# Projection front of a hybrid decoder layer: convolution taps begun inside the projection loop, narrow matmuls placed in row and column groups

### Which function is being tuned?

```python
D_MODEL, SEQ, DEPTH = 2048, 256, 1
D_CONV, CONV_WIDTH = 512, 31
GLA_HEADS, GLA_DK, GLA_DV, GLA_RANK, GLA_CHUNK = 4, 128, 256, 16, 64
FOX_HEADS = 4
N_GROUPS, EXPERTS_PER_GROUP, D_EXPERT = 4, 8, 512

h = rmsnorm(x, norm1_g)
(c_a, c_g, g_q, g_k, g_v, g_g, g_low, f_q, f_k, f_v, f_f) = split(h @ w_in)   # g_low 16 columns, f_f 4
u = c_a * sigmoid(c_g)
y = causal_depthwise_conv(u, conv_w) + conv_b            # 31 taps, then layer norm and silu
...
kv = einsum('bhncd,bhnce->bhnde', k_end, vh)             # GLA: one state for each chunk of 64 tokens
state[n] = decay[n] * state[n - 1] + kv[n]
o = att @ vh + q_dec @ state[n - 1]
...
x = x + concatenate([y_conv, y_gla, y_fox]) @ w_out
t = rmsnorm(x, norm2_g)
g_logits = t @ wg + bg                                   # 4 columns: top 1 group
e_logits = t @ we + be                                   # 32 columns: top 2 experts of the group
x = x + sum over chosen experts of gate * swiglu_expert(t)
out = rmsnorm(x, final_norm_g)
```

### Which lines change?

Five things are changed, all ahead of the expert loop.

1. The transposes of the vectors and taps move from behind the sixth chunk to the start of the loop's second round. Sigmoid and product of the convolution follow the fourth chunk, and ten taps are done inside the projection loop, so that fewer stand between the later steps.
2. The small projection writes four column groups of 32 (one for every fourth block of rows) at once instead of one group of 48. VectorE copies the four parts, and one matmul with a 0/1 matrix adds them up, behind the first eight matmuls of the next half.
3. The first GLA state matmuls are chunks 0 and 1 of all heads, which lie in rows 0 to 63 and 64 to 127, written to different banks; chunk 2 follows later. Before, it was chunks 0 and 2, and chunk 1 later.
4. The GLA outputs go by token half and then by kind: four full-array matmuls, then those of the states, instead of head by head.
5. The router's matmuls alternate between column groups 0 and 64. ScalarE and VectorE copy one each (VectorE ahead of its scaling of normed rows), and a matmul with a 0/1 matrix turns and adds them.

```diff
@@ ScalarE @@
             for j in range(1, T_HALVES + 2):
                 split_hi(j)
+                if j == 9:
+                    act.wait_ge(proj_read, 4 * CC)
+                    nc.scalar.activation(conv_y, conv_y, ACT.Sigmoid).then_inc(sig_made, 1)
...
-            act.wait_ge(small_done, 1)
+            act.wait_ge(small_parted, 1)
             nc.scalar.activation(x_lo[1][:, :, :], x_lo[0][:, :, :].bitcast(F32), ACT.Copy).then_inc(x_lo_moved, 1)
-            act.wait_ge(proj_read, 6 * CC)
-            nc.scalar.activation(conv_y, conv_y, ACT.Sigmoid).then_inc(sig_made, 1)
...
-                act.wait_ge(gla_o_done, TT * (h + 1))
+                act.wait_ge(gla_o_done, H + h + 1)
@@ VectorE @@
             for m in range(T_HALVES // 2):
                 split_lo(2 * m + 2)
                 if m == 0:
                     dve.wait_ge(r_copied, 1)
+                elif m == 3:
+                    dve.wait_ge(rows_turned, 1)
+                    V.tensor_copy(vecT[:, :], bank[3][:, 0:NVEC])
+                    V.tensor_copy(tapT[:, :], bank[3][:, P:P + TAPS * CC]).then_inc(vecs_made, 1)
+                elif m > 3:
+                    conv(2)
                 for c in range(CC):
                     if c == CC - 1:
                         dve.wait_ge(w_free[(2 * m + 1) % 3], (2 * m + 1) // 3 + 1)
                     else:
                         dve.wait_ge(proj_done, m * (CC - 1) + c + 1)
                     at_t = (m % 3 * 2 + m // 3) * CC + c
                     V.tensor_tensor(projT[:, at_t * T:(at_t + 1) * T], bank[4 + c][:, 0:T], r_spread[:, :],
                                     ALU.mult).then_inc(proj_read, 1)
                 if 2 * m + 3 <= T_HALVES:
                     split_lo(2 * m + 3)
+                if m == 3:
+                    dve.wait_ge(sig_made, 1)
+                    link(V.tensor_tensor(conv_u, conv_u, conv_y, ALU.mult))
+                    dve.wait_ge(vecs_made, 1)
+                if m >= 3:
+                    conv(2)
-            dve.wait_ge(rows_turned, 1)
-            V.tensor_copy(vecT[:, :], bank[3][:, 0:NVEC])
-            V.tensor_copy(tapT[:, :], bank[3][:, P:P + TAPS * CC]).then_inc(vecs_made, 1)
+            dve.wait_ge(small_parted, 1)
+            V.tensor_copy(small_parts, bank[3][:, 0:T]).then_inc(small_copied, 1)
             dve.wait_ge(small_done, 1)
...
-            dve.wait_ge(sig_made, 1)
-            link(V.tensor_tensor(conv_u, conv_u, conv_y, ALU.mult))
             conv(3)
...
-            conv(2)
+            conv(1)
...
-            conv(5)
+            conv(3)
...
-            conv(3)
+            conv(2)
...
-            conv(5)
+            conv(4)
...
-            conv(5)
+            conv(4)
...
             for h in range(H):
-                dve.wait_ge(kv_done, h + 1)
-                V.tensor_copy(state(h, 0), bank[4 + h][:, 0:DV])
-                V.tensor_copy(state(h, 2), bank[4 + h][:, DV:2 * DV]).then_inc(state_made, 1)
+                dve.wait_ge(kv_done, 1)
+                a, cols = 4 + h // 2 * 2, slice(h % 2 * DV, h % 2 * DV + DV)
+                link(V.tensor_copy(state(h, 0), bank[a][:, cols]))
+                V.scalar_tensor_tensor(state(h, 1), state(h, 0), decay[:, NCH * h + 1:NCH * h + 2],
+                                       bank[a + 1][:, cols], ALU.mult, ALU.add).then_inc(state_made, 1)
...
             V.reciprocal(r2, rt2).then_inc(h2_made, 1)
+            dve.wait_ge(arena_cleared, 1)
+            dve.wait_ge(logitsT_done, 1)
+            V.tensor_copy(logitsT[64:64 + NG + NE, :], bank[3][64:64 + NG + NE, 0:T]).then_inc(logitsT_made, 1)
             dve.wait_ge(h2_made, 1)
             V.tensor_scalar(mixT[:, 8:16, :].rearrange("p a b -> p (a b)"), y[:, 1, :], r2[:, 1:2], None,
                             ALU.mult).then_inc(h2_made, 1)
@@ TensorE @@
                             with pe.If(i > 0):
+                                pe.wait_ge(params_in, 16 * 12)
+                                pe.wait_ge(r_copied, 1)
+                                nc.tensor.transpose(bank[3][:, 0:NVEC], vec_rows, ident[0:NVEC, 0:NVEC])
+                                nc.tensor.transpose(bank[3][:, P:P + TAPS * CC], tap_rows,
+                                                    ident[0:TAPS * CC, 0:TAPS * CC]).then_inc(rows_turned, 1)
...
             pe.wait_ge(vecs_made, 1)
             for k in range(KD):
-                ins = mm(bank[3][0:48, 0:T], w_small[:, k, :], hT[:, k, :], start=(k == 0), stop=(k == KD - 1))
-            ins.then_inc(small_done, 1)
+                ins = mm(bank[3][32 * (k % 4):32 * (k % 4) + 32, 0:T], w_small[:, k, :], hT[:, k, :], start=(k < 4),
+                         stop=(k >= KD - 4), skip_group_check=True)
+            ins.then_inc(small_parted, 1)
...
+            def sum_small():
+                pe.wait_ge(small_sum_made, 1)
+                pe.wait_ge(small_copied, 1)
+                mm(bank[3][0:48, T:2 * T], small_sum, small_parts, start=True, stop=True).then_inc(small_done, 1)
+
+            tokens(sum_small)
...
             for h in range(H):
-                pe.wait_ge(kend_made, h + 1)
-                kv(h, 0, bank[4 + h][:, 0:DV])
-                kv(h, 2, bank[4 + h][:, DV:2 * DV]).then_inc(kv_done, 1)
+                pe.wait_ge(kend_made, h // 2 * 2 + 2)
+                for n in range(2):
+                    ins = kv(h, n, bank[4 + h // 2 * 2 + n][:, h % 2 * DV:h % 2 * DV + DV])
+            ins.then_inc(kv_done, 1)
             tokens()
+            pe.wait_ge(state_made, H)
             for h in range(H):
-                pe.wait_ge(state_made, h + 1)
-                kv(h, 1, bank[4 + h][:, 0:DV]).then_inc(kv_done, 1)
+                kv(h, 2, bank[4 + h][:, 0:DV]).then_inc(kv_done, 1)
             tokens()
-            for h in range(H):
-                pe.wait_ge(state_made, H + h + 1)
-                for t in range(TT):
+            for t in range(TT):
+                for h in range(H):
+                    pe.wait_ge(state_made, H + h + 1)
+                    mm(bank[4 + h][:, t * DV:(t + 1) * DV], att[:, h, t * P:(t + 1) * P],
+                       gla_v[:, t, h * DV:(h + 1) * DV], start=True, stop=False, skip_group_check=True)
+                for h in range(H):
+                    for n in range(max(2 * t, 1), 2 * t + 2):
...
             def route(c):
                 pe.wait_ge(x1T_made, TT * (c + 1))
                 for k in range(4 * c, 4 * c + 4):
-                    ins = mm(bank[3][0:NG + NE, 0:T], wr[:, k, :], x1T[:, k, :], start=(k == 0), stop=(k == KD - 1))
+                    rows = slice(64 * (k % 2), 64 * (k % 2) + NG + NE)
+                    ins = mm(bank[3][rows, 0:T], wr[:, k, :], x1T[:, k, :], start=(k < 2), stop=(k >= KD - 2),
+                             skip_group_check=True)
...
-            pe.wait_ge(logitsT_made, 1)
+            pe.wait_ge(arena_cleared, 1)
+            pe.wait_ge(logitsT_made, 2)
             for t in range(TT):
-                ins = nc.tensor.transpose(bank[3][:, 64 * t:64 * t + NG + NE], logitsT[0:NG + NE, t * P:(t + 1) * P],
-                                          ident[0:NG + NE, 0:NG + NE])
+                ins = mm(bank[3][:, 64 * t:64 * t + NG + NE], logitsT[0:64 + NG + NE, t * P:(t + 1) * P],
+                         logit_sum[0:64 + NG + NE, :], start=True, stop=True)
```

More of the change, by code:

```diff
@@ L154, in hybrid_layer @@
         count_i = g_flat[:, 2 * P:2 * P + T].bitcast(I32)
-        w_small = gla_v_flat[:, 0:KD * 48].rearrange("p (k c) -> p k c", k=KD)
+        w_small = gla_v_flat[:, 0:KD * 32].rearrange("p (k c) -> p k c", k=KD)
+        small_sum = gla_v_flat[:, KD * 32:KD * 32 + 48]
+        small_parts = g_flat[:, 2 * P + T:2 * P + 2 * T]
         w2 = gla_v_flat[:, 768:768 + GLA_KEY]
@@ L240, in hybrid_layer @@
         vecs_made = sem("vecs_made")
+        small_sum_made = sem("small_sum_made")
+        small_parted = sem("small_parted")
+        small_copied = sem("small_copied")
         small_done = sem("small_done")
@@ L397, in hybrid_layer @@
         ids_i = rcarve(1)[0:NE].bitcast(I32)
+        logit_sum = rcarve(NG + NE)
         marks = rcarve(PER_EXPERT)[0:NE]
@@ L526, in _ @@
             nc.gpsimd.memset(ones_mean[:, :], 1.0 / D_CONV)
-            nc.gpsimd.memset(w_small[:, :, 4:32], 0.0)
+            nc.gpsimd.memset(w_small[:, :, FH:16], 0.0)
+            nc.gpsimd.memset(small_sum[:, 16:32], 0.0)
             nc.gpsimd.memset(restart[:, :], 1.0)
@@ L539, in _ @@
             nc.gpsimd.tensor_copy(count[:, :], count_i).then_inc(consts_made, 1)
+            pool.wait_ge(consts_made, 2)
+            for g in range(4):
+                for c in (0, 16):
+                    ins = nc.gpsimd.tensor_copy(small_sum[32 * g:32 * g + 32, 2 * c:2 * c + 16],
+                                                ident[32 * g:32 * g + 32, 32 * g + c:32 * g + c + 16])
+            ins.then_inc(small_sum_made, 1)
+            pool.wait_ge(small_sum_made, 1)
             def row(ap):
@@ L547, in _ @@
```

(58 more changed lines are left out.)

### What did one profiled run look like?

How to read it: one execution, slowest core, us unless ns; L and a number is a source line. 1 busy time by engine, 2 the same in 40 slices (tenths; PEclk the granted TensorE clock), 3 DMA queues, 4 the chain that set the end, 5 groups by cost and what they waited for, 6 DMA issues and landing times.

```text
span 1301.3 us, 21597 instructions
## 1 busy us (share of the span) xinstructions
PE 1077.5 (83%) x8158; PEld 631.2 (49%) x8159; DVE 488.9 (38%) x850; ACT 284.9 (22%) x350; POOL 26.2 (2%) x56
## 2 busy tenths in 40 slices
PE   9999999999998677767778888767766788866774
PEld 8999888868876333323323333322322333322321
DVE  5543399996535222232222222232222222232223
ACT  5333265246422111110011111110000011110002
POOL 1202020000000000000000000000000000000000
PEclk9999999999999898787889999887888799997877
DMA  8546533533669599999999999999999999999994
GB/s 324 190 158 187 194 130 129 194 130 145 243 226 388 238 430 428 427 431 431 428 427 429 432 428 428 428 432 429 428 428 429 432 428 428 428 433 428 428 428 195
DMA packets 59355, 448.74 MB, mean 345 GB/s; under 512 B 4094, under 2 KB 4224, under 8 KB 35648
## 3 DMA queue, kind: packets, MB, share of 16 engines
q1 hardware_dynamic: 58320, 446.71, 83.2%
q0 software_dynamic: 720, 0.60, 0.4%
q10 hardware_dynamic: 288, 1.06, 0.2%
HBM read 446.25 MB, written 2.10 MB: 345 GB/s over the span
## 4 chain that ended last, share of the span: by engine, by line
PE 52%; DMA 38%; DVE 4%; issue 3%; ACT 2%; SPq 1%; DVEq 0%; ACTq 0%
DMA wbuf<-in_ffn_w_up 33%; PE bank L1628 16%; PE bank L1307 8%; PE bank L1425 7%; PE bank L1384 5%; PE bank L1661 4%; DMA arena<-in_ffn_w_up 3%; PE bank L1673 2%; PE bank L1609 2%; PE bank L1356 2%; DMA wbuf<-in_ffn_w_down 2%; DVE w_split L848 1%; PE bank L1333 1%; SPq L432 1%; PE bank L1618 1%
## 5 line engine op out<-in xcount | busy, mean ns | idle before, releaser
L1628 PE MATMUL bank<-wbuf,arena 128*32 128x256 f32 (+1 forms) x2656 | 249.7, 510 | 127.7 <-DMA wbuf<-in_ffn_w_up 111.6
L1628 PEld LDWEIGHTS bank<-wbuf,arena 128*32 128x32 f32 (+1 forms) x2656 | 113.9, 142 | 266.8 <-DMA wbuf<-in_ffn_w_up 129.9
L1256 DVE TENSOR_TENSOR y<-bank,y 128x512 f32<-128x512 f32 x240 | 146.2, 680 | 135.4 <-PE bank L1673 135.4
L1208 DVE TENSOR_TENSOR arena<-bank,arena 128x128 f32<-128x128 f32 (+1 forms) x30 | 9.4, 313 | 496.5 <-ACT arena L768 496.5
L848 DVE TENSOR_TENSOR w_split<-wbuf,w_split 128x4096 fp32r<-128x4096 f32 x29 | 128.2, 4421 | 79.6 <-ACT w_split L619 79.5
L619 ACT ACTIVATE w_split<-wbuf 128x4096 fp32r<-128x4096 f32 x29 | 105.2, 3627 | 149.1 <-DMA wbuf<-in_w_in 121.4
L763 ACT ACTIVATE arena<-bank 128x256 f32<-128x256 f32 (+1 forms) x30 | 12.6, 419 | 553.4 <-PE bank L1628 553.4
L1661 PE MATMUL bank<-wbuf,arena 128*32 128x512 f32 (+1 forms) x960 | 126.7, 595 | 0.9 <-DMA wbuf<-in_ffn_w_down 0.9
L1628 PE MATMUL bank<-hT,arena 128*32 128x256 f32 (+1 forms) x432 | 87.3, 518 | 37.1 <-DMA arena<-in_ffn_w_up 26.9
L1673 PE MATMUL bank<-arena 32*128 32x512 f32 (+1 forms) x480 | 93.4, 615 | 26.6 <-ACT arena L773 26.6
L1628 PE MATMUL bank<-arena 128*32 128x256 f32 (+1 forms) x432 | 87.2, 517 | 0.0
(11 more groups left out here) (329 smaller groups left out, 987.9 us busy)
## 6 DMA issues: line engine op xcount, KB each, us to landing
wbuf<-in_ffn_w_down SPq DMA_DIRECT2D x60, 2048.0 KB, 21.7
wbuf<-in_ffn_w_gate SPq DMA_DIRECT2D x45, 2048.0 KB, 18.7
wbuf<-in_ffn_w_up SPq DMA_DIRECT2D x45, 2048.0 KB, 23.1
wbuf<-in_w_in SPq DMA_DIRECT2D x21, 2048.0 KB, 7.7
hT<-in_ffn_w_gate SPq DMA_DIRECT2D x15, 2048.0 KB, 26.8
arena<-in_ffn_w_up SPq DMA_DIRECT2D x15, 2048.0 KB, 31.2
wbuf<-in_w_out SPq DMA_DIRECT2D x8, 2048.0 KB, 8.1
y<-in_x SPq DMA_DIRECT2D x4, 1024.0 KB, 8.6
```

The costliest lines, as they stand in the source:

```text
L1256: V.tensor_tensor(cols, bank[SCATTER_BANK[s]][:, :], cols, ALU.add).then_inc(y_added, 1)
L1628: ins = mm(bank[4][S * j:S * (j + 1), 0:width], xTe[:, kk * S:(kk + 1) * S], weights[j // (J // 2)][:, a:a + width], start=(kk == 0), stop ...
```

### How fast was the old version?

| What | Where or how much |
|---|---|
| TensorE matmul busy | 1077.5 us, 83% of the span |
| VectorE busy | 488.9 us, 38% |
| ScalarE busy | 284.9 us, 22% |
| Transposed chunks end, row transposes and small projection | 152.10 to 160.12 us |
| First matmul of the FoX scores | 184.42 us |
| First FoX probabilities turned | 199.74 us |
| First GLA states | 251.59 to 255.24 us |
| GLA outputs | 279.37 to 288.93 us |
| First matmul of the first expert block | 430.82 us |
| DMA in the slices from 455 us on | 425 to 433 GB/s in nearly every one |

### What was expected?

TensorE was taken to bound the front; 4.7 - 1.3 + 1.8 + 1.7 + 1.0 + 1.5 = 9.4 us, less 0.3 for small waits, gave 9.1 saved: 1293.4 us, range 1290.0 to 1297.5.

### Faster or slower?

The edit saved 0.88% of the run time.

The kernel takes 1291.36 us, median of four runs (1289.88 to 1292.56), against 1302.28 before (median of four as well): 10.9 us less. The ratio is 0.9912, with an interval of 0.9901 to 0.9924. The profiled execution after took 1291.49 us, its span is 1289.7 us.

A forecast was written before the change was run, and what follows sets the result against it.

The forecast's parts named there:

- TensorE bounds the front: Ahead of the first expert block at 430.82 us, TensorE's other waits are under 2 us each; its savings reach the end nearly whole.
- The small projection and the row transposes save 4.7 us: Small projection from 7.11 us to 2.2, plus 0.45 for summing and perhaps 0.2 wait; moved transposes save 0.45.
- the taps ahead of a bank's reads cost 1.3: Two conv taps before the fifth chunk's reads: first read ends near 130.4 us, TensorE wants the bank at 129.1.
- the 0.45 counted for them: Row transposes moved off the wait for vector copies: 0.45 us saved, part of the 4.7.
- The states save 1.8 us: First GLA states, 3.72 us for 16 instructions with 64 rows: pairing by row group saves 1.8, overlap unproven.
- The outputs save 1.7 us: GLA outputs: four changes between full-array and half-array matmuls instead of sixteen save 1.7 us.
- The router saves 1.0 us in the first chunk and 1.5 at the end: Router in two column groups halves 1.92 us a chunk: first gives 1.0, last three 2.0 less about 0.5 for a copy.
- 0.3 us is enough for small waits: VectorE, just in time around 184 and 199 us, loses about 4 us of work; 0.3 taken off for small waits.
- the strongest case against: VectorE, with ten taps in the projection loop, holds banks and small copy some 10 us: 1303.5 us; no separate chance given.
- the forecast 9.1: Total saving forecast for the whole change: terms summing to 9.4 us, less 0.3 for small waits.

### Why was the prediction right, and where its reading was not?

The forecast was 1293.4 us in a range of 1290.0 to 1297.5, faster with a chance of 0.91. Measured were 1291.36 us against 1302.28, a ratio of 0.9912. **The main cause is TensorE time taken out ahead of the expert loop: narrow matmuls run side by side in row and column groups, and full-array and half-array matmuls take turns less often. Most of it reaches the end only because the convolution's work was moved out of VectorE's way.** The first expert block begins 9.84 us earlier, and the stream of expert weights behind it, at 429 GB/s in both kernels, keeps that lead. With everything changed but the move of the convolution and its row transposes the kernel took 1299.57 us, so some 8 of the 10.9 us hang on the move (8.2 by the medians, 6.6 at the first expert block in the profiled executions, 4.0 of them between the first GLA states and the convolution's mean). The move alone gave 1300.66 us.

- **TensorE bounds the front, and what it saves before the first expert block reaches the end.** Right for the whole change: 9.84 us there, 9.89 in the wait for weights near 1240 us.
- **The small projection and the row transposes save 4.7 us, and the taps ahead of a bank's reads cost 1.3.** Measured together 4.58 instead of 3.4. The 7.11 us of the small projection became 1.93 and 0.60 for the sum. The taps cost a wait of 0.59, as the split ahead of them ended 0.6 us sooner (126.2, not 126.8). As the small projection still begins 0.15 us earlier, moving the row transposes brought about 0.75: the 0.45 counted for them was the wait for the copies alone, without the transposes' own time. Only sizes were off.
- **The states save 1.8 us when paired by row group, which no row had shown to overlap.** Right: 1.72. Sixteen instructions of 64 rows took 2.00 us, as long as eight did before.
- **The outputs save 1.7 us by four changes between full-array and half-array matmuls instead of sixteen.** Measured 2.07, from 9.56 to 7.49 us. The Trainium skill, in TensorEngine Tiling (Array Packing), Key Properties, says that changing the tiling mode drains the array. This trace agrees: the same matmuls in another order took 2.07 us less.
- **The router saves 1.0 us in the first chunk and 1.5 at the end.** Measured 0.86 and 1.30. The 1.5 was 2.0 of matmul less 0.5 for a copy, but halving the last three chunks (5.56 us) would be 2.8. Their matmuls took 2.26 less, and 0.96 of that was lost again before the router's mask was used (waits of 0.69 and 0.98 us instead of 0.47 and 0.39, and 0.61 for the sum instead of 0.31 for plain transposes).
- **VectorE, just in time at the scores and the probabilities, loses about as much work as TensorE gains, so 0.3 us is enough for small waits.** Up to the first states this held: of 4.58 us, 4.18 were left, and another 0.23 went behind them. What the sum did not say is how much hangs on it. It set the move down as a cost of 1.3 us and gave it no term of its own, when it is what the other terms depend on. The small projection regrouped alone had TensorE 4.62 us ahead at the GLA gate matmuls and 2.06 at the first states, both counted from the start of the small projection, because TensorE waited 1.3 us for the scaled q and 0.7 for the probabilities; the kernel took 1301.01 us, not told apart from before. With the move the two together kept 4.06 us and took 1297.44.
- **Terms were added as if independent, and the strongest case against was taps that hold banks for 10 us.** The taps inside the projection loop cost 0.59 us, and the move as a whole was a gain. The place missed was behind the first states: states, outputs and router changed alone took 1300.04 us, and the GLA part gave nothing at the convolution's mean, as TensorE waited 2.50 us for state copies behind twenty tap operations. The new order of the states had a part in that: TensorE now waits for all four heads' copies (done at 267.15 us) where it had waited for each head's (the first done at 264.48, 1.9 us ahead of it). With all but the move changed it waited 2.64 us there and then ran 5.5 us at a granted clock of 0.69. Putting only three of the five taps ahead of these copies later, with all engines' work the same, brought 1299.57 down to 1296.01 us. The Trainium skill, in TensorEngine Tiling (Array Packing), PSUM Bottleneck, warns that after tiling has sped up TensorE the copies out of PSUM may become the bottleneck; this trace agrees: TensorE's wait ends with the last of these copies.

So TensorE's matmuls are where the time came from, and VectorE's order of work is why it could be kept; neither alone gives the result. At the first states the move alone was 1.45 us ahead of the kernel before, the small projection alone 2.06, and both together 4.06, more than the sum.

The lead at the first expert block is 0.7 us above the forecast 9.1; the largest part of that is the cost of the taps, which was sized too high. The difference of the medians is another 1.0 us above that lead, for which no run gives a cause.

Three things stay open. Of the parts of the move (transposes of the rows, sigmoid and product, ten taps) none was moved by itself; only the place of three taps was tried. In the profiled executions the gather of the first rows is only 8.30 us earlier, as the 24 warming matmuls ahead of it took 5.49 us instead of 4.20 (granted clock 0.50 against 0.67), yet the first expert matmul is 9.84 us earlier. The gather isn't what ends last there: with the convolution moved alone it came 1.26 us later than before and the first expert matmul 0.37 earlier. What TensorE's sequencer waits for in the 3.84 us ahead of that matmul (5.64 before) was not tried. And 1.5 us of the difference between the two spans lie in the last block's clock, most likely by chance: 64 matmuls there took 6.52 us in the kernel before and 4.97 to 5.35 in each of the seven others that were profiled.

### What carries over to other kernels?

When an engine without waits is sped up, ask for each saving which hand-over comes next and by how much the other engine is early there: here VectorE had 1.2 us of slack at the scores and none at the turned probabilities, and savings of 4.6 us met it. Look also at what a new order makes the first engine wait for: four heads' copies at once are done later than the first head's. Filler work on the second engine, such as convolution taps, goes where that engine idles and not in front of a copy that the first engine waits for. An operation group that takes longer than its instructions should (twelve transposes in 2.46 us instead of 1.47) can be a wait in disguise that the list of waits leaves out.

### What did the runs show of the hardware?

Matmuls on rows 0 to 63 and 64 to 127 with different banks as output overlapped fully: 2.00 us for sixteen instructions instead of 3.72. Four column groups of 32 took 1.93 us for 32 instructions, 0.06 each, against 0.22 in one group of 48; two groups of 36 columns took 1.06 us for eight, against 1.92. Eight full-array instructions in a row took 1.89 us, where a pair between half-array ones had taken 0.70. After a wait of 2.64 us TensorE did eight 64-row matmuls at a granted clock of 1.00, and over the 5.5 us behind them its mean was 0.69, between the two levels of 1.2 and 2.4 GHz; sixteen matmuls took 5.51 us instead of 3.94, 1.6 us on top of the wait. After a wait of 2.50 us in another run the same sixteen took 5.37 at 0.70, and with the wait gone and all else the same 3.96.
